# Both additions of a row tile moved from GpSimd to DVE, routing reordered behind them, ranks one tile later

## The diff under test

GpSimd keeps only the scatters. DVE makes both additions right behind the scalings that feed them. In DVE's order `route_a(t - 2)` moves from the head of tile t to behind its second addition, and `route_b` runs for tile t - 4 in place of t - 3. TensorE ranks tile t - 4 in place of t - 3; the ranks of tile 5 come between the loop and the shared expert. ScalarE takes the first square root ahead of the copy of transposed rows, and rounds the shared weights at the end of a tile. The scale and shift rows of the second norm are stored permuted, so the permuting access is in the second scaling and no more in the addition.

```diff
--- before.py
+++ after.py
             pool.wait_ge(tab_init, 16)
             for t in range(NT):
-                r, c = slice(0, ROWS[t]), t // (SEQ // P)
-                if t >= LAG:
-                    pool.wait_ge(slots_s, t - LAG + 1)
-                    scatter_slots(t - LAG, 0, TOPK // 2)
-                pool.wait_ge(x_in[t], 32)
-                pool.wait_ge(res_s, t + 1)
-                pool.tensor_tensor(xf(t)[r, :], xf(t)[r, :], tmpf[r, :], ALU.add).then_inc(x1_s, 1)
-                if t >= LAG:
-                    scatter_slots(t - LAG, TOPK // 2, TOPK)
-                pool.wait_ge(h2a_s, t + 1)
...
-                pool.tensor_tensor(h2p[t % 2][r, :].rearrange("p (k q) -> p q k", k=KD),
-                                   junkf[r, :].rearrange("p (q k) -> p q k", k=KD),
-                                   rowsb[r, 2, c, :].rearrange("p (q k) -> p q k", k=KD), ALU.add).then_inc(h2_s, 1)
-            for t in range(NT - LAG, NT):
                 pool.wait_ge(slots_s, t + 1)
                 scatter_slots(t, 0, TOPK)
@@ -979,20 +960,20 @@
                 if t >= 1:
                     act.wait_ge(h2_s, t)
                 act.activation(junkf[r, :], pair(2 * (t % 2))[r, :], ACT.Square, accum_out=ss1[r, t:t + 1]).then_inc(ssm_s, 1)
+                act.wait_ge(msm_s, t + 1)
+                act.activation(r1[r, t:t + 1], ss1[r, t:t + 1], ACT.Sqrt).then_inc(sqm_s, 1)
                 if t >= 1:
                     h2t_copy(t - 1)
-                if 1 <= t < 4:
-
-                    act.wait_ge(wsh_s, 48)
-                    act.activation(sh_hi(t - 1), sh_raw(t - 1), ACT.Copy).then_inc(wsh_hi, 1)
-                act.wait_ge(msm_s, t + 1)
-                act.activation(r1[r, t:t + 1], ss1[r, t:t + 1], ACT.Sqrt).then_inc(sqm_s, 1)
                 if t == NT - 1:
                     sh_silu(0)
                 act.wait_ge(x1_s, t + 1)
                 act.activation(junkf[r, :], xf(t)[r, :], ACT.Square, accum_out=ss2[r, t:t + 1]).then_inc(ssx_s, 1)
                 act.wait_ge(msx_s, t + 1)
                 act.activation(r2[r, t:t + 1], ss2[r, t:t + 1], ACT.Sqrt).then_inc(sqx_s, 1)
+                if 1 <= t < 4:
+
+                    act.wait_ge(wsh_s, 48)
+                    act.activation(sh_hi(t - 1), sh_raw(t - 1), ACT.Copy).then_inc(wsh_hi, 1)
 
             def round_gate_up(e):
 
@@ -1211,14 +1192,18 @@
                 dve.wait_ge(bg_in, 16 * sum(1 + (g is not None) for _, _, g in VECS[:i + 1]))
                 dve.wait_ge(row_mm, i + 1)
                 for c in range(2):
-                    row = rowsb[:, kind, c, :]
-                    link(dve.tensor_tensor(row, pair(6 if c == 0 else 4), brow, ALU.add))
+                    row, sums_c = rowsb[:, kind, c, :], pair(6 if c == 0 else 4)
+                    by_k = row.rearrange("p (k q) -> p q k", k=KD)
                     if kind == 1:
-                        dve.scalar_tensor_tensor(row, row, 1.0, grow, ALU.add, ALU.mult).then_inc(row_s, 1)
-                    elif gain_row is not None:
+                        link(dve.tensor_tensor(acc[c], sums_c, brow, ALU.add))
+                        dve.scalar_tensor_tensor(by_k, acc[c].rearrange("p (q k) -> p q k", k=KD), 1.0,
+                                                 grow.rearrange("p (q k) -> p q k", k=KD), ALU.add, ALU.mult).then_inc(row_s, 1)
+                    elif kind == 2:
+                        dve.tensor_tensor(by_k, sums_c.rearrange("p (q k) -> p q k", k=KD),
+                                          brow.rearrange("p (q k) -> p q k", k=KD), ALU.add).then_inc(row_s, 1)
+                    else:
+                        link(dve.tensor_tensor(row, sums_c, brow, ALU.add))
                         dve.tensor_tensor(row, row, grow, ALU.mult).then_inc(row_s, 1)
-                    else:
-                        dve.sem_inc(row_s, 1)
             pooling()
 
 
@@ -1328,8 +1313,6 @@
             dve.wait_ge(row_s, 8)
             for t in range(NT):
                 r, c = slice(0, ROWS[t]), t // (SEQ // P)
-                if t >= 2:
-                    route_a(t - 2)
                 if t == NT - 1:
                     sh_x(0)
                 dve.wait_ge(ssm_s, t + 1)
@@ -1338,18 +1321,30 @@
                 link(dve.reciprocal(r1[r, t:t + 1], r1[r, t:t + 1]))
                 dve.scalar_tensor_tensor(tmpf[r, :], pair(2 * (t % 2))[r, :], r1[r, t:t + 1], rowsb[r, 0, c, :],
                                          ALU.mult, ALU.mult).then_inc(res_s, 1)
+                dve.wait_ge(res_s, t + 1)
+                dve.wait_ge(x_in[t], 32)
+                dve.tensor_tensor(xf(t)[r, :], xf(t)[r, :], tmpf[r, :], ALU.add).then_inc(x1_s, 1)
                 if t == NT - 1:
                     sh_x(1)
-                if t >= 3:
-                    route_b(t - 3)
+                if t >= 4:
+                    route_b(t - 4)
                 if t == NT - 1:
                     sh_acts(0)
                 dve.wait_ge(ssx_s, t + 1)
                 mean_eps(ss2[r, t:t + 1]).then_inc(msx_s, 1)
                 dve.wait_ge(sqx_s, t + 1)
                 link(dve.reciprocal(r2[r, t:t + 1], r2[r, t:t + 1]))
-                dve.scalar_tensor_tensor(junkf[r, :], xf(t)[r, :], r2[r, t:t + 1], rowsb[r, 1, c, :],
+                dve.scalar_tensor_tensor(junkf[r, :].rearrange("p (k q) -> p k q", k=KD),
+                                         xf(t)[r, :].rearrange("p (q k) -> p k q", k=KD), r2[r, t:t + 1],
+                                         rowsb[r, 1, c, :].rearrange("p (k q) -> p k q", k=KD),
                                          ALU.mult, ALU.mult).then_inc(h2a_s, 1)
+                dve.wait_ge(h2a_s, t + 1)
+                if t >= 2:
+                    dve.wait_ge(h2_st[t % 2], 16 * (t // 2))
+                    dve.wait_ge(h2t_mm, t - 1)
+                dve.tensor_tensor(h2p[t % 2][r, :], junkf[r, :], rowsb[r, 2, c, :], ALU.add).then_inc(h2_s, 1)
+                if t >= 2:
+                    route_a(t - 2)
                 if 2 <= t < 5:
 
                     m = t - 2
@@ -1394,6 +1389,7 @@
                 dve.wait_ge(round_gu, 2 * e + m + 1)
                 split_rest(dve, e, m).then_inc(lo_gu, 1)
 
+            route_b(NT - 4)
             sh_act_rest(0)
             route_b(NT - 3)
             for t in range(1, NT - 1):
@@ -1721,8 +1717,8 @@
                 def between():
                     if t >= 2:
                         logits(t - 2)
-                    if t >= 3:
-                        rank(t - 3)
+                    if t >= 4:
+                        rank(t - 4)
                 mix(t, between)
                 if t >= 1:
                     h2_t(t - 1)
@@ -1772,6 +1768,7 @@
                     ins = pe.transpose(bank(3)[:, P * k:P * k + ROWS[t]], acts[r, P * k:P * (k + 1)], ident[r, r])
                 ins.then_inc(sht_mm, 1)
 
+            rank(NT - 4)
             pe.wait_ge(wsh_lo, 3)
             pe.wait_ge(res_s, NT - 1)
             sh_in(0)
```

More of the change, by code:

```diff
@@ L757, in scatter_slots @@
                                             bounds_check=slot_bound, oob_is_err=False).then_inc(tab_st, 16)
-            LAG = 4
             pool.wait_ge(tab_init, 16)
             for t in range(NT):
-                r, c = slice(0, ROWS[t]), t // (SEQ // P)
-                if t >= LAG:
-                    pool.wait_ge(slots_s, t - LAG + 1)
-                    scatter_slots(t - LAG, 0, TOPK // 2)
-                pool.wait_ge(x_in[t], 32)
-                pool.wait_ge(res_s, t + 1)
-                pool.tensor_tensor(xf(t)[r, :], xf(t)[r, :], tmpf[r, :], ALU.add).then_inc(x1_s, 1)
-                if t >= LAG:
-                    scatter_slots(t - LAG, TOPK // 2, TOPK)
-                pool.wait_ge(h2a_s, t + 1)
-                if t >= 2:
-                    pool.wait_ge(h2_st[t % 2], 16 * (t // 2))
-                    pool.wait_ge(h2t_mm, t - 1)
-                pool.tensor_tensor(h2p[t % 2][r, :].rearrange("p (k q) -> p q k", k=KD),
-                                   junkf[r, :].rearrange("p (q k) -> p q k", k=KD),
-                                   rowsb[r, 2, c, :].rearrange("p (q k) -> p q k", k=KD), ALU.add).then_inc(h2_s, 1)
-            for t in range(NT - LAG, NT):
                 pool.wait_ge(slots_s, t + 1)
```

## The computation

```python
mix = jnp.concatenate([pool, attn], axis=-1) @ w_out
x = x + gt_m * rmsnorm(mix, norm_gains[1])
h = (rmsnorm(x, norm_gains[2]) * (1 + sc_f) + sh_f).reshape(B * T, D)
ffn = routed_moe(h, ...) + swiglu(h, ws_gate, ws_up, ws_down)
```

## Baseline

| | |
|---|---|
| time, median of 3 runs | 1448.12 us (1446.77 to 1448.97) |
| span of the profiled execution | 1445.5 us |
| TensorE busy | 1323.6 us, 92% |
| DVE busy | 897.0 us, 62% |
| ScalarE busy | 741.2 us, 51% |
| GpSimd busy | 530.3 us, 37% |
| chain that ended last | PE 46%, DMA 27%, DVE 11%, SyncE queue 6% |
| GpSimd `x + tmpf` (L768) | 9 times, 22.0 us, 2443 ns each |
| DMA busy in the last 24 of 40 slices | mostly nine tenths, about 300 GB/s |

### Its profile

How to read it: one execution, slowest core, us unless ns; L and a number is a source line. 1 busy time by engine, 2 the same in 40 slices (tenths; PEclk the granted TensorE clock), 3 DMA queues, 4 the chain that set the end, 5 groups by cost and what they waited for, 6 DMA issues and landing times.

```text
span 1445.5 us, 25999 instructions
## 1 busy us (share of the span) xinstructions
PE 1323.6 (92%) x5756; PEld 910.8 (63%) x5757; DVE 897.0 (62%) x1401; ACT 741.2 (51%) x1063; POOL 530.3 (37%) x359
## 2 busy tenths in 40 slices
PE   7999997899998999999899999998999999999950
PEld 2457654545455777677676667776777777777730
DVE  3566666916887646667566675576666456676616
ACT  4200006725335446666566665676666456676623
POOL 1100000013666422445445454544445454455430
PEclk9999999999999999999999999999999999999975
DMA  9944404042221636999999999999999888899966
GB/s 342 303 157 160 154 8 121 1 161 88 88 81 45 233 116 231 331 294 326 325 293 321 308 323 307 310 295 312 302 327 313 228 219 262 277 322 315 296 160 220
DMA packets 121321, 335.17 MB, mean 232 GB/s; under 512 B 26289, under 2 KB 28437, under 8 KB 121028
## 3 DMA queue, kind: packets, MB, share of 16 engines
q1 hardware_dynamic: 82344, 279.40, 54.1%
q0 software_dynamic: 38656, 55.16, 17.5%
q10 hardware_dynamic: 284, 0.16, 0.1%
HBM read 306.64 MB, written 62.32 MB: 255 GB/s over the span
## 4 chain that ended last, share of the span: by engine, by line
PE 46%; DMA 27%; DVE 11%; SPq 6%; issue 4%; ACT 3%; POOL 1%; DVEq 1%; ACTq 0%; POOLq 0%
DMA raw<-in_w_up_dram 23%; PE ps L1732 8%; PE ps L1733 8%; PE ps L1734 8%; PE ps L1591 5%; PE ps L1832 5%; DMA arena<-in_w_ada_dram 3%; SPq L596 3%; PE ps L1685 3%; PE ps L1812 3%; DVE arena L1208 1%; SPq L664 1%; SPq L558 1%; PE ps L1596 1%; PE ps L1566 1%
## 5 line engine op out<-in xcount | busy, mean ns | idle before, releaser
L798 POOL DMA_INDIRECT y_acc<-arena,idxs x166 | 318.3, 1918 | 357.7 <-DMA y_acc<-arena,idxs 210.8
L498 DVE TENSOR_TENSOR lo_ring<-raw,hi_gate_up (+1 forms) x128 | 287.6, 2289 | 152.7 <-ACT hi_gate_up L1001 152.7
L1001 ACT ACTIVATE hi_gate_up<-raw (+1 forms) x128 | 238.1, 1909 | 109.0 <-SPq L678 80.8
L1732 PE MATMUL ps<-hi_gate_up,xTh 128*128 x664 | 266.2, 401 | 7.9 <-DVE xTl L1432 5.1
L1734 PE MATMUL ps<-hi_gate_up,xTl 128*128 x664 | 259.2, 390 | 0.0
L1733 PE MATMUL ps<-lo_ring,xTh 128*128 x664 | 259.0, 390 | 0.0
L1832 PE MATMUL ps<-raw,aT 128*128 x332 | 159.0, 602 | 10.0 <-ACT aTh L1061 9.8
L1732 PEld LDWEIGHTS ps<-hi_gate_up,xTh 128*128 128x128 f32 x664 | 124.8, 188 | 37.5 <-issue 14.1
L1734 PEld LDWEIGHTS ps<-hi_gate_up,xTl 128*128 128x128 f32 x664 | 124.6, 188 | 25.0
L1733 PEld LDWEIGHTS ps<-lo_ring,xTh 128*128 128x128 f32 x664 | 124.8, 188 | 24.3
L1591 PE MATMUL ps<-arena 128*128 128x384 f32 (+1 forms) x432 | 134.2, 472 | 1.1 <-DVE arena L1172 1.1
(11 more groups left out here) (254 smaller groups left out, 1924.5 us busy)
## 6 DMA issues: line engine op xcount, KB each, us to landing
raw<-in_w_gate_dram SPq DMA_DIRECT2D x128, 512.0 KB, 5.8
raw<-in_w_up_dram SPq DMA_DIRECT2D x128, 512.0 KB, 8.6
raw<-in_w_down_dram SPq DMA_DIRECT2D x64, 1024.0 KB, 11.7
arena<-in_w_ada_dram SPq DMA_DIRECT2D x32, 512.0 KB, 6.8
arena<-in_x_prompt_dram SPq DMA_DIRECT2D x16, 512.0 KB, 7.2
arena<-in_w_ada_dram SPq DMA_DIRECT2D x3, 2048.0 KB, 16.7
x_rows<-arena SPq DMA_DIRECT2D x8, 512.0 KB, 2.9
h_rows<-arena SPq DMA_DIRECT2D x8, 512.0 KB, 2.6
```

The lines of the kernel that those rows point to most:

```text
L498: return eng.tensor_tensor(lo_of(e, m), raw_of(e, m), hi_of(e, m).bitcast(F32), ALU.subtract)
L798: pool.indirect_dma_start(out=y_acc[h], out_offset=bass.IndirectOffsetOnAxis(ap=idxs[b][:, 0:1], axis=0), in_=yw[b][:, HALF[h]], in_offset ...
L1001: act.activation(hi_of(e, m), raw_of(e, m), ACT.Copy).then_inc(round_gu, 1)
L1732: pe.matmul(out, at_h[:, k, :], w_h, start=first, stop=False)
```

## Measured

The kernel now needs 0.8% more time.

The changed kernel takes 1457.32 us (median of 7 runs), the kernel before 1446.77 us beside it (7 runs): a ratio of 1.008, 95% interval 1.0063 to 1.0098. By the medians it is 10.6 us slower, by the interval 9 to 14. The profiled execution's span is 1455.1 us, against 1445.5. (A little of the difference lies outside the span: time less span is 1.7 to 1.9 us in the runs of the kernel before and 2.1 to 2.6 in those of the changed one.)

What follows compares the result with a forecast made beforehand. The prediction took TensorE as nearly always busy where the change acts, other engines only keeping ahead. Its terms, -3.4 -1.7 +1.6 +12.3 +1.8 = +10.6 us, gave 1458.7; it predicted 1458 us, range 1451 to 1465.

Steps and rivals of the forecast that it cites:

- a sum of +10.6 us: Whole kernel: -3.4 -1.7 in the loop, +1.6 +12.3 +1.8 behind it, giving 1458.7 us.
- 14.2 us behind the product: Rank behind the shared expert's first product comes this late, not 1.9 us: 12.3 us of idle TensorE.
- a term that was mis-sized: Last tile's second scaling on DVE, put at 1.3 us within the 14.2 us up to the rank.
- its largest term: Behind the loop, TensorE idles 12.3 us at the rank needing tile 6's mask and tile 5's destinations.
- 3.4 us of waits: In the loop, TensorE's idle time at ranks waiting for the row before's destinations goes: -3.4 us.
- 1.7 us of slow clock: In the loop, half a tile's product behind one wait took 8.81 us, usually 7.08; the further 1.7 goes.
- 15 us a tile: In the loop, DVE with the additions needs some 15 us a tile, under TensorE's 17.
- 1.6 us more than the gap of 5.7 us: Before the shared expert's first product, a rank needing 7.3 us of DVE work makes it start 1.6 us later.
- 1.8 us for one more slow start: Behind the new long TensorE wait, the next product starts at nearly half speed, costing 1.8 us more.
- let the delay through to the end: Tables, expert weights and gathers hang on events behind the late rank, so the delay should reach the end.
- The rival: Expert stage, DMA nine tenths busy, absorbs the late start; loop gain and smoother DVE remain: 1444 us; chance of faster 0.08.

Runs made afterwards that it cites:

- the order of the last tile cured: Changed kernel, last tile reordered: route_a of tile 6 before sh_acts(0), ranks and slots of tiles 5 and 6 spread out; 1444.31 us, ratio 0.9987; with plain rows 1440.84, 0.996.
- the kernel with the routing first: Changed kernel with route_a of tile 6 and route_b of tile 5 moved ahead of sh_acts(0) in the last tile; 1443.49 us, ratio 0.9988.

## Review

### Why the prediction was right

**What the change did.** Both additions of a row tile went from GpSimd to DVE, DVE's routing of older tiles was put behind them, ranks came a tile later. Time rose from 1446.8 to 1457.3 us (ratio 1.008). The forecast was 1458 us from a sum of +10.6 us. The stretch that the change acts on, from the first transposes of the loop to the first gather of the expert stage, grew from 201.5 to 211.9 us: +10.3.

**Main cause: a rank behind the loop waits 13.2 us.** In the turn of the last row tile, number 8, DVE routes tile 6 only behind tile 8's whole chain. That chain waits for the shared expert's first product, and the rank that TensorE does next needs that routing. So DVE idles for 9.14 us during the product, then TensorE for 13.23 us. The prediction put the rank 14.2 us behind the product; it came 15.1 us behind it (457.35 to 472.47). The 0.9 us are mostly the second scaling, which permutes now and takes 2.04 us where 1.3 was put in: a term that was mis-sized. Moving just this routing and the slots of tile 5 into DVE's idle time took the wait away and brought the kernel from a ratio of 1.008 to 0.9988, 1443.5 us. Leaving the routing late and moving TensorE's ranks behind the next products took it away as well (0.9979, with the scale and shift rows stored plainly, which alone moved the ratio by 0.0005).

**The loop.** Forecast: 3.4 us of waits and 1.7 us of slow clock go, 5.1 in all. Measured: all waits went and the loop is 6.3 us shorter. DVE was put at 15 us a tile; it was busy for 72.4 of the 80 us from 350 to 430, 14.9 us in each tile of 16.45. That late ranks and additions on DVE are both needed, with the routing at the end of DVE's tile as the change has it, was shown apart: with ranks a tile earlier each of six tiles waits some 5 us (1490.0 us); with the additions back on GpSimd waits of 0.2 to 1.2 us return in the loop and the kernel takes 1467.8 us. ScalarE's new order was not undone alone; what it is worth is not shown.

**The wait in front of the shared expert's first product.** Forecast: 1.6 us more than the gap of 5.7 us. Measured from the end of the last mixing product: 5.7 us before (445.8 to 451.5), 7.1 after (442.4 to 449.5), 1.4 more. Taking this wait away alone left the next one at 13.1 us and gave 1451.8 us: the two are in series.

**The slow stretch.** Forecast: 1.8 us for one more slow start. Behind the 13.2 us wait some eleven matmuls came 0.43 us apart instead of 0.23, 2.3 us. The first product had a slow start before and after, and it grew by 0.7 us (7.1 to 7.8 us for the product). But in the kernel before the last ranks' 2.2 us wait was followed by a slow stretch, and after the change it was not, which gave 1.6 us back. In all: -6.3 +1.4 +0.7 +13.2 +2.3 -1.6 = +9.7, of the +10.3 measured.

**What the sum left out.** Storing the scale and shift rows permuted lengthens four row operations before the loop, which took 1.95 us each instead of 1.23. The loop began 2.9 us later in the profile of the changed kernel, about 2 us later in the mean of all profiles. With the order of the last tile cured, plain rows gave 1440.8 us against 1444.3 in one pair run on one chip, and ratios of 0.9983 against 0.9988, with overlapping intervals, in another.

**The end.** The prediction let the delay through to the end. Most of it came through: the cure that shortened the stretch by 14.8 us shortened the time by 13 us. The first gather of the changed kernel is 13.2 us later than before, the end of the profile 9.6. The expert stage took 920.4 us before and 916.7 after, and 914.3 to 920.2 in the others; one same kernel gave 916.7 and 918.5. It was not the late start that shortened it: the kernel with the routing first starts its gathers at 523.2 us, earlier than before, and took 915.7. The two kernels with the loop of before (one of them with two calls swapped) took longest, 920.4 and 920.2, and all with the changed orders 914.3 to 919.0, so the change may itself have shortened this stage; what sets these 4 us is open. The rival, that the expert stage would absorb the delay and leave 1444 us, falls.

**How much of the hit is luck.** The mechanism and its largest term were right. That the total came within 1 us was in part luck: a later start of the loop (2.9 us in the profiles) was left out of the sum, and a shorter expert stage (3.7 us) as well, and the two nearly cancel.

### What to carry to other kernels

When work moves in one engine's order, follow the last turns of the loop by hand, where the steady pattern breaks: here the loop gained 6.3 us and what follows it lost 16.6 (10.3 + 6.3). A call that another engine waits for belongs in front of a long wait in its own engine's order, or the other engine has to ask for it later: both took the 13.2 us away here. An idle stretch of one engine that is followed at once by an idle stretch of the other is a sign that a swap of two calls is worth a try. A wait of TensorE costs more than its length if the clock has fallen behind it: 5.3 us of waiting in each tile cost 7.5.

### What the runs showed of the hardware

- A wait's price in clock: with the ranks a tile early, 5.3 us of waiting in each tile made a tile 7.5 us longer, and the mean granted clock from 340 to 440 us was 0.86, a mix of the levels of 1.2 and 2.4 GHz. Behind waits of 0.85 and 1.22 us the next half tile ran at full speed (7.11 us), behind 1.95 us it took 8.81. Behind 2.2 us it was slow in the kernel before and not in the changed one: the same wait does not always bring it.
- Reading 1024 floats with a stride of 8 costs DVE 0.8 us (2.03 to 2.08 us for 1.23 to 1.29), whether it is the scaling with three operands or the addition that does it; writing them 128 floats apart costs 0.7 (1.95 for 1.23). GpSimd's addition in the kernel before writes the same way, and five of its eight full tiles took 2.37 to 2.42 us, next to 2.34 to 2.37 for additions without permutation. The other three, 3.56 to 4.35 us, were issued while DVE ran an operation with two inputs of 2.28 us, so the mean over all eight, 3.03 us, is not the price of the permutation.
- DVE's last operation for the slots, on 6 numbers per partition, took 1.44 us in the kernel before and 0.17 after. Before, it ended with GpSimd's addition, and TensorE's rank waited for it. So up to 1.3 us of each such wait that the profile charges to DVE was GpSimd's.
